# Group norm of four heads: one reciprocal and one root for all, spread back over the partitions by products

## The chip, the cores and the metric

The kernel runs on one core of one Trainium2 chip. The metric is the device time of one execution in microseconds (us), lower is better. The program is a single launch.

## The reference, cut to what matters

Two batches go through the same trunk of two layers: a prompt of 256 tokens and 8 samples of 4 tokens, 288 tokens in all, with a model width of 1024. A layer mixes tokens (retention with four heads of width 128, and a causal depthwise convolution of 31 taps on the other half of the width), and then runs a mixture of 16 experts of which each token uses two. The part that the change touches is the group norm of the retention output, head by head, and the gate behind it:

```
o, s_new = retention(q, k, v, ret_state)           # o: tokens x 4 heads x 128
mu  = mean(o, axis=-1);  var = mean(square(o - mu), axis=-1)
o   = (o - mu) * rsqrt(var + EPS) * g_ret_gn
ret_out = silu(g) * o
mix = concat([ret_out, conv_out]);  x = x + gt1 * (mix @ w_out)
```

## The kernel before, in words

All activations stand feature by token: partitions hold 128 features, the free dimension holds the 288 tokens. `xT` is the residual stream in eight such blocks, `hT` the input of the next matrix product in eight blocks, `ps` the eight banks of PSUM, `ring` twelve slots of 1 MB for weights, `arena` scratch space. Everything is float32, and a product on TensorE is issued as two instructions. Each engine has its own program; they meet by semaphores (`V.name`, waited for with `wait_ge`), and the order on each engine is the order in which the code is written. The body of a layer is a loop that runs twice.

Weights are loaded by SyncE in a fixed order into the ring, four slots to a group. A slot may be loaded again when TensorE has freed it. In the mixer, slots hold in turn the input projection, slabs of the modulation matrix `w_mod` (products with 32 stationary columns in four column groups, `mod_slab`), and the output projection. Behind the mixer come the experts: for each, four slots of gate, of up and of down weights.

The stage of the change, on TensorE: `head_output(h)` makes the four heads, `head_sum(h)` sums each over its 128 partitions by a product with a matrix of ones, VectorE subtracts the mean (`center(h)`, line 1120), ScalarE squares (`square_head`), and `head_squares(h)` sums the squares over the partitions by a product with ones, so that each of the 128 partitions of a PSUM bank holds the same variances of the 288 tokens. Between these stand the first four output blocks' products with the convolution half (`out_block(m, CONV_K)`), then one modulation slab (`mod_slab(1, 2, ...)`, which writes bank 1 and so waits until `var_ready` has reached 3, that is until VectorE has read that bank), a drain, and then the same output blocks with the four retention heads (`RET_K`), which wait for `gn_mixed`, head by head.

On VectorE, for each head: `head_var(h)` scales the variance and adds EPS (line 994) and takes the reciprocal (line 995), both on 128 partitions by 288 tokens; ScalarE takes the root of it (`root_head`); `head_mix(h)` multiplies the centred head with it (line 1138) and then with the gate (line 1139), which already holds silu(g) times the group norm's gain, and writes `hT`. The four heads are interleaved, two ahead.

Behind the output blocks, `add_gated` (lines 1015 to 1021) adds them to the residual; then come the second norm, two or one more modulation slabs, the routing, and the experts.

Of the kernel before, what the change touches and what calls it, by code (L numbers as in the profile page):

```python
# [11 lines left out]
T = SEQ + NS  # L12
P = 128
KC = D // P
TILES = [(0, P), (P, P), (2 * P, NS)]
H, DH = 4, 128
# [4 lines left out]
E, GROUPS, EPG = 16, 4, 4  # L21
# [16 lines left out]
M_SH1, M_SC1, M_GT1, M_SH2, M_SC2, M_GT2 = 0, 8, 16, 24, 32, 40  # L38
# [6 lines left out]

CONST = [("ident", 128), ("tri", 128), ("ones", 128), ("fold", 2 * NC), ("decay", 4 * 128), ("sdecay", 4 * NS),
         ("cos", T), ("sin", T), ("qdec", 4 * (P + NS)), ("kdec", 12), ("smask", B), ("iota", 2 * BLK),
         ("ekey", E), ("gkey", GROUPS), ("valid", 3)]
COFF, _o = {}, 0
for _n, _w in CONST:  # L50
    COFF[_n] = (_o, _w)
# [4 lines left out]
def constants():  # L56

    c = {}
    i = np.arange(P)
    c["ident"] = np.eye(P)  # L60
    c["tri"] = (i[:, None] < i[None, :]).astype(float)
    c["ones"] = np.ones((P, P))
    fold = np.zeros((P, 2, NC))
    for r in range(P):
        if r % 32 < NC:
            fold[r, (r // 32) % 2, r % 32] = 1.0
    c["fold"] = fold.reshape(P, -1)
    scale = DH ** -0.5
    rel = i[None, :] - i[:, None]
    c["decay"] = np.stack([np.where(rel >= 0, np.exp(np.maximum(rel, 0) * g), 0.0) * scale for g in LG], 1).reshape(P, -1)  # L70
    s = np.arange(NS)
    srel = s[None, :] - s[:, None]
    same = (s[None, :] // T_DEC == s[:, None] // T_DEC) & (srel >= 0)
    sd = np.zeros((P, 4, NS))
    for h, g in enumerate(LG):
        sd[:NS, h] = np.where(same, np.exp(np.maximum(srel, 0) * g), 0.0) * scale
    c["sdecay"] = sd.reshape(P, -1)
    half = DH // 2
    inv = (np.float32(10000.0) ** (-np.arange(half, dtype=np.float32) / np.float32(half))).astype(np.float32)
    pos = np.concatenate([np.arange(SEQ), PAST + s % T_DEC]).astype(np.float32)  # L80
    ang = (pos[None, :] * inv[:, None]).astype(np.float32).astype(np.float64)
    c["cos"] = np.concatenate([np.cos(ang), np.cos(ang)], 0)

    c["sin"] = np.concatenate([np.sin(ang), -np.sin(ang)], 0)
    qi = np.concatenate([np.arange(P) + 1, s % T_DEC + 1])
    c["qdec"] = np.broadcast_to(np.stack([np.exp(qi * g) for g in LG]).reshape(1, -1), (P, 4 * (P + NS)))
    kd = np.zeros((P, 3, 4))
    for h, g in enumerate(LG):
        kd[:, 0, h] = kd[:, 1, h] = np.exp((P - 1 - i) * g) * scale
        kd[:NS, 2, h] = np.exp((T_DEC - 1 - s % T_DEC) * g) * scale  # L90
    c["kdec"] = kd.reshape(P, -1)
    sm = np.zeros((P, B))
    sm[s, s // T_DEC] = 1.0
    c["smask"] = sm
    c["iota"] = np.broadcast_to(np.arange(2 * BLK) % BLK, (P, 2 * BLK))
    c["ekey"] = np.broadcast_to(E - np.arange(E), (P, E))
    c["gkey"] = np.broadcast_to(GROUPS - np.arange(GROUPS), (P, GROUPS))
    v = np.ones((P, 3))
    v[NS:, 2] = 0.0
    c["valid"] = v  # L100
    return np.ascontiguousarray(np.concatenate([c[n] for n, _ in CONST], 1).astype(np.float32))
# [14 lines left out]
def hybrid_step_kernel(nc, x_prompt, x_sample, state_ret, state_conv, c_prompt, c_sample, w_mod, b_mod, g_mix_norm,  # L116
# [4 lines left out]
    ALU, ACT, AX = mybir.AluOpType, mybir.ActivationFunctionType, mybir.AxisListType  # L121
    ctx = ExitStack()
    with ctx:
# [6 lines left out]
        hT = sb("hT", [P, KC, T])  # L130
# [20 lines left out]
        ps = ctx.enter_context(nc.psum_tensor("ps", [P, 8, 512], f32))  # L151

        def C(name):
            o, w = COFF[name]
            return cst[:, o:o + w]

        ident = C("ident")
        ones = C("ones")
# [22 lines left out]
        proj = cut("mix", 16, T)  # L181
# [21 lines left out]
        oS = proj[:, 8:12, :]  # L203
        S_a = big[:, :, :].rearrange("p a b -> p (a b)")[:, 0:2 * B * DH]
        S_b = full[:, 0:2 * B * DH]
        gn_rstd, gn_sq = proj[:, 0:4, :], proj[:, 4:8, :]
# [18 lines left out]
        selT = cut("moe", T)  # L225
        assert used["moe"] <= cbt_start

        HEAD_BANK, SUM_BANK, VAR_BANK, OUT_BANK = (4, 5, 2, 0), (3, 7, 4, 5), (1, 2, 0, 3), (7, 4, 5, 6)
        STATE_BANKS = ((0, 1), (2, 3))
        STATE_ORDER = (2, 3, 0, 1)  # L230

# [19 lines left out]
        inproj_done z_sig a_ready proj_copied conv_ready sconv_ready a_trans atok_copied atok_stored hist_stored rot_ready  # L251
        qd_ready ln_sum ln_centered ln_sq ln_var ln_scaled ln_sig mix_conv score_done sc_ready v_trans v_copied
        k_trans kd_ready g_sig st_done s1_copied sf_ready sf_stored Sa_loaded Sb_loaded vmask_ready snew_done
        snew_ready states_stored Sa_stored o_done o_copied gn_sum gn_centered gn_sq gn_var gn_mixed outproj_done x_mid
        norm2_sq norm2_sum h2_ready h2_trans h2_copied logits_done lg_ready ex_ready m_ready pos_done route_ready
        dchain pchain sel0_ready g0_done x0_copied gt0_done sel_ready gathered xrow_copied xg_trans xg_copied
        gate_done up_done sig_done gated h_act trans_done hT_copied selw_ready selT_done selT_copied
# [6 lines left out]
        V = type("Signals", (), S)  # L264
# [105 lines left out]
        def _(pe):  # L370
            def mm(out, lhsT, rhs, start, stop):
                return nc.tensor.matmul(out, lhsT, rhs, start=start, stop=stop, skip_group_check=True)  # L372
# [64 lines left out]
            with pe.Fori(0, L) as l:  # L437
# [125 lines left out]
                def head_squares(h):  # L563
                    pe.wait_ge(V.gn_sq, h + 1)
                    if h == 0:
                        pe.wait_ge(V.var_ready, 2)
                    elif h < 3:
                        pe.wait_ge(V.o_copied, h + 2)
                    mm(ps[:, VAR_BANK[h], 0:T], ones, gn_sq[:, h, :], True, True).then_inc(V.gn_var, 1)

                def out_block(m, ks):
                    for k in ks:
# [32 lines left out]
                pe.wait_ge(V.var_ready, 3)  # L605
                mod_slab(1, 2, layer_load(1))
                pe.drain().then_inc(V.mod2_done, 1)
                for m in range(4):
                    for k in RET_K:
                        if m == 0:  # L610
                            pe.wait_ge(V.gn_mixed, k + 1)
                        last = out_block(m, [k])
                    last.then_inc(V.outproj_done, 1)
                    if m == 0:
                        pe.wait_ge(V.mod2_evac, 3)
                        mod_folds(1, 0, kd[:, 0, :]).then_inc(V.mod2_fold, 1)
# [185 lines left out]
        def _(act):  # L802
# [3 lines left out]
            def root(buf):  # L806

                a(buf, buf, ACT.Sqrt).then_inc(V.rstd_ready, 1)
# [22 lines left out]
            with act.Fori(0, L) as l:  # L831
# [43 lines left out]
                    act.wait_ge(V.gn_centered, h + 1)  # L875
                    a(gn_sq[:, h, :], oS[:, h, :], ACT.Square).then_inc(V.gn_sq, 1)

                def root_head(h):
                    act.wait_ge(V.var_ready, 3 + h)
                    root(gn_rstd[:, h, :])  # L880

                act.wait_ge(V.k_trans, 3)
                act.wait_ge(V.qd_ready, 1)
                act.wait_ge(V.mod2_done, 2)
# [14 lines left out]
                square_head(1)  # L899
                square_head(2)  # L900
                square_head(3)
                for h in range(H):
                    root_head(h)
                act.wait_ge(V.mod2_done, 3)
                a(kd[:, 0, :], ps[:, 1, :]).then_inc(V.mod2_evac, 1)

# [1 line left out]
                for k in range(KC):  # L908
                    act.wait_ge(V.x_mid, k + 1)
                    a(sq2[:, k, :], xT[:, k, :], ACT.Square).then_inc(V.norm2_sq, 1)  # L910
                act.wait_ge(V.var_ready, 3 + H)
                root(stat[:, 1, :])
                act.wait_ge(V.mod2_done, 4)
                a(kd[:, 1, :], ps[:, 6, :]).then_inc(V.mod2_evac, 1)
# [52 lines left out]
        def _(dve):  # L967
# [24 lines left out]
            def inverse_var(ch, dst, src, n):  # L992

                ch.link(v.tensor_scalar(dst, src, 1.0 / n, EPS, ALU.mult, ALU.add))
                v.reciprocal(dst, dst).then_inc(V.var_ready, 1)

            def modulated(ch, bank, sh, sca, nth, done):

                inverse_var(ch, stat[:, 1, :], ps[:, bank, 0:T], D)
                dve.wait_ge(V.rstd_ready, nth)  # L1000
                ch.link(v.tensor_tensor(hT[:, :, :], xT[:, :, :], bc(stat[:, 1, :], KC), ALU.mult))  # L1001
                smp = hT[:, :, SEQ:T].rearrange("p k (b t) -> p k b t", b=B)
                ch.link(v.tensor_tensor(smp, smp, mod[:, sca:sca + KC, 1:NC].unsqueeze(3).to_broadcast([P, KC, B, T_DEC]), ALU.mult))
                v.tensor_tensor(smp, smp, mod[:, sh:sh + KC, 1:NC].unsqueeze(3).to_broadcast([P, KC, B, T_DEC]), ALU.add)
                for k in range(KC):
                    last = v.tensor_scalar(hT[:, k, 0:SEQ], hT[:, k, 0:SEQ], mod[:, sca + k, 0:1], mod[:, sh + k, 0:1],  # L1006
                                           ALU.mult, ALU.add)
                last.then_inc(done, 1)
# [14 lines left out]
            with dve.Fori(0, L) as l:  # L1023
# [104 lines left out]
                        last = v.scalar_tensor_tensor(part, part, CDEC_S[h], ps[:, STATE_BANKS[i % 2][g], :], ALU.mult, ALU.add)  # L1128
                    last.then_inc(V.snew_ready, 1)

                def head_var(h):
                    dve.wait_ge(V.gn_var, h + 1)
                    inverse_var(ch, gn_rstd[:, h, :], ps[:, VAR_BANK[h], 0:T], DH)

                def head_mix(h):

                    dve.wait_ge(V.rstd_ready, 3 + h)
                    ch.link(v.tensor_tensor(oS[:, h, :], oS[:, h, :], gn_rstd[:, h, :], ALU.mult))
                    v.tensor_tensor(hT[:, h, :], oS[:, h, :], proj[:, 12 + h, :], ALU.mult).then_inc(V.gn_mixed, 1)


                dve.wait_ge(V.ln_var, 1)
# [14 lines left out]
                dve.wait_ge(V.mod2_fold, 1)  # L1157
                for j in range(2):
                    add_mod_bias(ps[:, 6, j * 128:j * 128 + KC * NC], 2 + j).then_inc(V.mod2_added, 1)
                head_var(0)  # L1160
                head_var(1)
                head_mix(0)
                head_var(2)
                head_mix(1)
                head_var(3)
                head_mix(2)
                head_mix(3)
                dve.wait_ge(V.mod2_added, 2)
                add_gated(ch, lambda m: OUT_BANK[m % 4], M_GT1, V.outproj_done, V.x_mid, range(4))
                dve.wait_ge(V.mod2_fold, 2)  # L1170
# [2 lines left out]
                ch.link(scale_to_gain(M_SC2, R_GFFN))  # L1173
                add_gated(ch, lambda m: OUT_BANK[m % 4], M_GT1, V.outproj_done, V.x_mid, range(4, KC))
                dve.wait_ge(V.norm2_sum, 1)
                modulated(ch, 7, M_SH2, M_SC2, 3 + H, V.h2_ready)
                sample_state(0)
                sample_state(1)

# [295 lines left out]
```

## Time and profile before

| what | value |
|---|---|
| median of 3 runs | 1601.7 us (1600.15 to 1603.52) |
| profiled execution | 1603.47 us, its span 1601.9 us |
| TensorE products busy | 1500.6 us (94% of the span) |
| VectorE busy | 674.1 us (42%) |
| ScalarE busy | 234.0 us (15%) |
| mean granted TensorE clock | 0.949 |
| HBM read | 495.32 MB, 314 GB/s over the span |

The span is the time from the first to the last instruction in the profile; the time of the execution has a little around it. Busy shares are averages over stages with different limits. Lines are those of the kernel's file; line 372 is the helper that issues every product, line 375 the one that issues transposes, line 804 the one that issues every ScalarE operation, so for these the shape tells which operation it is. The first layer's stage lies at about 204 to 221 us, the second's at 996 to 1011 us.

### The profile page before, as it was taken

To read this page: it belongs to the slowest core of one execution; us is meant where nothing else is said; L and a number is where in the kernel's file an instruction comes from. 1 tells how busy PE (TensorE), PEld (TensorE's weight loads), DVE (VectorE), ACT (ScalarE), POOL (GpSimd) and SP (SyncE) were. 2 spreads that over 40 slices of the span, in tenths; PEclk is the share of its full clock that TensorE was granted. 3 is DMA by queue.
4 is the path that set the end of the run, shared out by engine and by line. 5 is a ranking of instruction groups with operands and counts; after the bars stand their busy time and mean duration, and the time that the engine had idled before them with its cause. 6 is when DMAs were issued, how large, how long until landed. Compare 5 with 4: busy or idle time off the path is not lost.

```text
span 1601.9 us, 19916 instructions
## 1 busy us (share of the span) xinstructions
PE 1500.6 (94%) x7061; PEld 696.5 (43%) x7062; DVE 674.1 (42%) x1955; ACT 234.0 (15%) x371; POOL 105.6 (7%) x146
## 2 busy tenths in 40 slices
PE   5798999999999999999968989989999999999996
PEld 2576775333333323333326768753333332333333
DVE  0279445333433333333331993364333433333333
ACT  2101211011111111111120113111111111111112
POOL 0071002000000000000000711020000000000000
PEclk9899788899999999999988997979999999999998
DMA  9734625999999986799990545089999999989990
GB/s 345 297 118 185 259 106 217 385 409 409 410 410 409 410 313 256 286 411 410 410 400 23 195 138 213 1 309 365 410 410 409 410 410 410 378 341 410 410 409 32
DMA packets 132130, 501.99 MB, mean 313 GB/s; under 512 B 9647, under 2 KB 10071, under 8 KB 131950
## 3 DMA queue, kind: packets, MB, share of 16 engines
q1 hardware_dynamic: 127036, 487.97, 77.5%
q0 software_dynamic: 3392, 11.01, 2.0%
q10 hardware_dynamic: 1666, 2.53, 0.5%
q8 instruction: 23, 0.38, 0.1%
q14 instruction: 13, 0.11, 0.0%
HBM read 495.32 MB, written 7.00 MB: 314 GB/s over the span
## 4 chain that ended last, share of the span: by engine, by line
PE 66%; SPq 15%; DVE 12%; DMA 3%; issue 2%; ACT 1%; PEldq 0%; POOLq 0%; PEld 0%; DVEq 0%; ACTq 0%
PE ps L372 62%; SPq L354 14%; DVE arena L1068 7%; PE ps L375 4%; DMA ring<-in_w_exp_up 2%; DMA arena<-in_w_conv 1%; DVE hT L1001 1%; ACT arena L804 1%; DVE hT L1006 0%; PEldq L786 0%; DVE arena L1079 0%; DVE arena L1080 0%; DVE arena L1078 0%; DVE arena L1077 0%; SPq L357 0%
## 5 line engine op out<-in xcount | busy, mean ns | idle before, releaser
L372 PE MATMUL ps<-ring,arena 128*64 128x512 f32 x3360 | 766.6, 600 | 8.9 <-DMA ring<-in_w_exp_gate 4.1
L372 PEld LDWEIGHTS ps<-ring,arena 128*64 128x64 f32 x3360 | 223.9, 137 | 456.1 <-issue 421.6
L1292 DVE SCALAR_TENSOR_TENSOR xT<-ps,mod,xT 128x256 f32<-128x256 f32 x280 | 134.1, 479 | 416.4 <-PE ps L372 416.4
L372 PE MATMUL ps<-arena 64*128 64x288 f32 (+6 forms) x1276 | 279.2, 499 | 22.7 <-DVE arena L1080 12.6
L372 PE MATMUL ps<-hT,ring 128*128 128x288 f32 x1024 | 257.7, 414 | 19.0 <-DVE hT L1006 18.7
L804 ACT ACTIVATE arena<-ps 128x512 f32<-128x512 f32 (+3 forms) x242 | 131.8, 552 | 947.0 <-PE ps L372 798.7
L372 PEld LDWEIGHTS ps<-hT,ring 128*128 128x128 f32 x1024 | 198.3, 194 | 77.0 <-issue 20.3
L372 PEld LDWEIGHTS ps<-arena 64*128 64x128 f32 (+5 forms) x1276 | 118.2, 183 | 227.8 <-issue 202.1
L1068 DVE SCALAR_TENSOR_TENSOR arena<-arena,wc 128x256 f32<-128x256 f32 x240 | 118.5, 574 | 0.0
L804 ACT ACT_TABLE_LOAD x49 | 62.9, 1283 | 305.5 <-PE ps L372 289.2
L375 PE MATMUL ps<-cst,arena 128*128 128x128 f32 (+5 forms) x501 | 77.3, 288 | 28.7 <-DVE arena L980 13.3
L375 PEld LDWEIGHTS ps<-cst,arena 128*128 128x128 f32 (+5 forms) x501 | 55.7, 144 | 72.9 <-issue 62.3
L1329 DVE COPY arena<-ps 128x512 f32<-128x512 f32 x35 | 24.2, 692 | 87.2 <-PE ps L375 87.2
L1320 DVE TENSOR_TENSOR arena<-ps,arena 128x512 f32<-128x512 f32 x35 | 24.2, 692 | 67.7 <-ACT arena L804 67.7
L1294 DVE TENSOR_TENSOR rtmp<-ps,rtmp 128x32 f32<-128x32 f32 x280 | 50.9, 182 | 0.0
L1327 DVE TENSOR_TENSOR arena<-ps,arena 128x512 f32<-128x512 f32 x35 | 24.2, 692 | 61.9 <-PE ps L372 61.9
L372 PE MATMUL ps<-ring,condT 128*32 128x512 f32 x384 | 47.7, 640 | 0.6 <-issue 0.4
L1399 POOL TENSOR_TENSOR arena<-arena,wc 128x128 f32<-128x128 f32 x62 | 32.7, 561 | 101.6 <-DVE arena L1054 101.1
L1372 POOL DMA_DIRECT2D out<-in_state_conv x2 | 1.1, 541 | 581.1 <-issue 548.5
L1052 DVE TENSOR_TENSOR arena<-ps,arena 128x256 f32<-128x256 f32 x8 | 3.4, 425 | 65.6 <-ACT arena L804 65.6
L372 PE MATMUL ps<-arena,cst 128*128 128x288 f32 x80 | 29.1, 504 | 1.6 <-DVE xT L1021 1.6
L1302 DVE TENSOR_SCALAR arena<-cst,slots,wts 128x128 f32<-128x128 f32 x105 | 30.0, 345 | 0.0
(147 smaller groups left out, 627.5 us busy)
## 6 DMA issues: line engine op xcount, KB each, us to landing
ring<-in_w_exp_gate SPq DMA_DIRECT2D x128, 1024.0 KB, 15.4
ring<-in_w_exp_up SPq DMA_DIRECT2D x128, 1024.0 KB, 17.1
ring<-in_w_exp_down SPq DMA_DIRECT2D x128, 1024.0 KB, 16.0
ring<-in_w_mod SPq DMA_DIRECT2D x48, 1024.0 KB, 8.6
ring<-in_w_in SPq DMA_DIRECT2D x24, 1024.0 KB, 18.4
ring<-in_w_out SPq DMA_DIRECT2D x8, 1024.0 KB, 7.7
big<-in_state_ret POOLq DMA_DIRECT2D x4, 512.0 KB, 10.8
arena<-in_state_ret POOLq DMA_DIRECT2D x4, 512.0 KB, 9.8
```

The source lines that it names most:

```text
L354: sp.dma_start(ring[:, s], exp_v[j][bass.ds(l * E + e, 1), q] .rearrange("a p k c -> (a p) k c")).then_inc(loaded[s], 16)
L372: return nc.tensor.matmul(out, lhsT, rhs, start=start, stop=stop, skip_group_check=True)
L375: return nc.tensor.transpose(out, in_, ident[0:n, 0:n])
L804: return nc.scalar.activation(out, in_, f, **kw)
L1068: ins = v.scalar_tensor_tensor(cT[:, ct, 0:SEQ], src, wcol, cT[:, ct, 0:SEQ], ALU.mult, ALU.add)
L1292: v.scalar_tensor_tensor(xT[:, c, 0:SEQ], ps[:, bank, 0:SEQ], mod[:, M_GT2 + c, 0:1], xT[:, c, 0:SEQ], ALU.mult, ALU.add)
L1294: last = v.tensor_tensor(rtmp[:, c, :], ps[:, bank, SEQ:T], rtmp[:, c, :], ALU.add)
L1302: last = v.tensor_scalar(selw1[:, t, :], iota, slots[:, 1, t:t + 1], wts[:, 1, t:t + 1], ALU.is_equal, ALU.mult)
L1320: v.tensor_tensor(hs, ps[:, 2, :], gs, ALU.mult).then_inc(V.gated, 1)
L1327: v.tensor_tensor(hs, ps[:, 3, :], hs, ALU.mult).then_inc(V.h_act, 1)
L1329: v.tensor_copy(h2T, ps[:, 4, :]).then_inc(V.hT_copied, 1)
L1399: last = gp.tensor_tensor(slot[:, k].rearrange("p c (b t) -> p c b t", b=B), win[:, :, :, tap:tap + T_DEC], wc[:, tap * CT:(tap + 1) * CT] ...
```

## The change

The constants get one more block, `hcol`: seven columns of zeros with a column of ones in the middle. Four columns cut from it at a place that depends on the head are zero but for the head's own. With them as the stationary operand, `head_squares(h)` writes to four rows of one bank, and the four products accumulate, so that row h holds the variances of head h. VectorE scales, and takes the reciprocal of, these four rows once; ScalarE takes one root. While that runs, VectorE multiplies the centred heads with the gate in place (`head_gate`). Then `head_spread(h)` copies row h to all 128 partitions of a bank by a product whose stationary operand is column h of the identity's first four rows, repeated 128 times; the fourth waits for the first head's multiply, since it reuses its bank. `head_mix(h)` multiplies the gated head with that bank and writes `hT`. The spreads stand on TensorE behind the modulation slab's drain and ahead of the return products.

```
-                    elif h < 3:
-                        pe.wait_ge(V.o_copied, h + 2)
-                    mm(ps[:, VAR_BANK[h], 0:T], ones, gn_sq[:, h, :], True, True).then_inc(V.gn_var, 1)
+                    last = mm(ps[0:H, 1, 0:T], C("hcol")[:, H - 1 - h:2 * H - 1 - h], gn_sq[:, h, :], h == 0, h == H - 1)
+                    if h == H - 1:
+                        last.then_inc(V.gn_var, 1)
+
+                def head_spread(h):
+                    if h == H - 1:
+                        pe.wait_ge(V.gn_mixed, 1)
+                    mm(ps[:, SPREAD_BANK[h], 0:T], ident[0:H, h:h + 1].to_broadcast([H, P]), gn_rstd[0:H, 0, :], True, True) \
+                        .then_inc(V.gn_spread, 1)
...
                 pe.wait_ge(V.var_ready, 3)
                 mod_slab(1, 2, layer_load(1))
                 pe.drain().then_inc(V.mod2_done, 1)
+                pe.wait_ge(V.rstd_ready, 3)
+                for h in range(H):
+                    head_spread(h)
...
-                for h in range(H):
-                    root_head(h)
+                act.wait_ge(V.var_ready, 3)
+                root(gn_rstd[0:H, 0, :])
...
-                def head_var(h):
-                    dve.wait_ge(V.gn_var, h + 1)
-                    inverse_var(ch, gn_rstd[:, h, :], ps[:, VAR_BANK[h], 0:T], DH)
+                def head_gate(h):
+                    dve.wait_ge(V.gn_sq, h + 1)
+                    last = v.tensor_tensor(oS[:, h, :], oS[:, h, :], proj[:, 12 + h, :], ALU.mult)
+                    if h == H - 1:
+                        ch.link(last)
 
                 def head_mix(h):
-
-                    dve.wait_ge(V.rstd_ready, 3 + h)
-                    ch.link(v.tensor_tensor(oS[:, h, :], oS[:, h, :], gn_rstd[:, h, :], ALU.mult))
-                    v.tensor_tensor(hT[:, h, :], oS[:, h, :], proj[:, 12 + h, :], ALU.mult).then_inc(V.gn_mixed, 1)
+                    dve.wait_ge(V.gn_spread, h + 1)
+                    v.tensor_tensor(hT[:, h, :], oS[:, h, :], ps[:, SPREAD_BANK[h], 0:T], ALU.mult).then_inc(V.gn_mixed, 1)
...
-                head_var(0)
-                head_var(1)
-                head_mix(0)
-                head_var(2)
-                head_mix(1)
-                head_var(3)
-                head_mix(2)
-                head_mix(3)
+                dve.wait_ge(V.gn_var, 1)
+                inverse_var(ch, gn_rstd[0:H, 0, :], ps[0:H, 1, 0:T], DH)
+                for h in range(H):
+                    head_gate(h)
+                for h in range(H):
+                    head_mix(h)
```

The later counts of `var_ready` and `rstd_ready` become 4 where they were 3 + H.

## Rows read from the trace of the kernel before

**Rows 1.** Page, chain of waits: shares of the span by engine.

```profile
PE 66%; SPq 15%; DVE 12%; DMA 3%; issue 2%; ACT 1%; PEldq 0%; POOLq 0%; PEld 0%; DVEq 0%; ACTq 0%
```

**Rows 2.** Chain of waits, 200 to 224 us: start us, us, what.

```profile
199.83 21.39 PE ps L372 x93
221.21 0.14 issue
```

**Rows 3.** Layer 0's stage: length; busy PE, PEld, DVE, ACT, POOL; clock; DMA; GB/s.

```profile
204.00:221.30 17.30, 17.21 (x77) 10.94 (x76) 13.19 (x19) 3.50 (x6) 3.75 (x2) 0.82 0.08 17
```

**Rows 4.** Timeline, layer 0: start us, us, engine, line, tiles, shape [idle before].

```profile
207.29 3.56 PE L372 MATMUL ps<-hT,ring 128*128 128x288 f32 x8
...
210.69 0.65 PE L372 MATMUL ps<-arena,cst 128*128 128x288 f32 x2
...
218.85 0.46 DVE L1139 TENSOR_TENSOR hT<-arena 128x288 f32<-128x288 f32 x1
...
221.35 2.20 PE L372 MATMUL ps<-hT,ring 128*128 128x288 f32 x8
...
223.66 0.19 DVE L1015 TENSOR_TENSOR rtmp<-ps,mod 128x32 f32<-128x32 f32 x1 [4.35 <-PE ps L372]
```

**Rows 5.** Timeline, layer 1.

```profile
998.87 2.10 PE L372 MATMUL ps<-hT,ring 128*128 128x288 f32 x8
...
1000.81 0.65 PE L372 MATMUL ps<-arena,cst 128*128 128x288 f32 x2
...
1001.29 2.10 PE L372 MATMUL ps<-hT,ring 128*128 128x288 f32 x8
...
1003.23 0.65 PE L372 MATMUL ps<-arena,cst 128*128 128x288 f32 x2
...
1007.69 3.64 PE L372 MATMUL ps<-ring,condT 128*32 128x512 f32 x32
...
1010.58 0.46 DVE L1139 TENSOR_TENSOR hT<-arena 128x288 f32<-128x288 f32 x1
...
1011.46 1.75 PEld L372 LDWEIGHTS ps<-hT,ring 128*128 128x128 f32 x8 [1.04 <-DVE hT L1139]
1011.47 2.20 PE L372 MATMUL ps<-hT,ring 128*128 128x288 f32 x8
```

**Rows 6.** VectorE's instructions grouped by line and shape: busy us, mean ns.

```profile
L995 DVE RECIPROCAL arena<-arena 128x288 f32<-128x288 f32 x8 | 15.6, 1954 | 0.3
...
L1120 DVE SCALAR_TENSOR_TENSOR arena<-ps,arena 128x288 f32<-128x288 f32 x8 | 3.7, 458 | 37.8 <-PE ps L372 37.8
...
L994 DVE TENSOR_SCALAR arena<-ps 128x288 f32<-128x288 f32 x8 | 3.5, 438 | 0.4 <-PE ps L372 0.4
...
L1138 DVE TENSOR_TENSOR arena<-arena 128x288 f32<-128x288 f32 x8 | 3.3, 410 | 0.0
```

**Rows 7.** SyncE's first weight loads behind layer 0's stage: start us, us, loads.

```profile
256.26 4.02 SPq L324 DMA_DIRECT2D ring<-in_w_mod  x4
```

**Rows 8.** Stretches of both layers' expert stages, columns as in rows 3.

```profile
412.00:555.00 143.00, 140.72 (x667) 46.44 (x665) 49.64 (x168) 18.36 (x25) 0.00 (x0) 1.00 1.03 410
...
1086.00:1096.00 10.00, 10.00 (x46) 2.88 (x42) 3.25 (x14) 1.37 (x2) 0.00 (x0) 0.93 0.79 263
```

**Rows 9.** State products and the clock behind them; the kernel's last transposes.

```profile
250.68 3.70 PE L372 MATMUL ps<-arena 32*128 32x512 f32 x8
...
252.50:254.50 2.00, 2.00 (x9) 0.71 (x11) 1.49 (x2) 0.44 (x1) 1.76 (x1) 1.00 0.00 0
254.50:256.50 2.00, 2.00 (x12) 0.43 (x8) 2.00 (x1) 0.00 (x0) 2.00 (x2) 0.52 0.00 0
...
258.00:260.00 2.00, 1.64 (x16) 0.26 (x8) 1.97 (x4) 0.24 (x1) 0.80 (x1) 1.00 0.95 328
...
1597.63 1.27 PE L375 MATMUL ps<-cst,hT 128*32 128x128 f32 x5
...
1599.50:1601.50 2.00, 0.00 (x0) 0.00 (x0) 0.00 (x0) 0.03 (x1) 0.00 (x0) 1.00 0.54 166
```

More of the change, by code:

```diff
@@ L47 @@
          ("cos", T), ("sin", T), ("qdec", 4 * (P + NS)), ("kdec", 12), ("smask", B), ("iota", 2 * BLK),
-         ("ekey", E), ("gkey", GROUPS), ("valid", 3)]
+         ("hcol", 2 * H - 1), ("ekey", E), ("gkey", GROUPS), ("valid", 3)]
 COFF, _o = {}, 0
@@ L95, in constants @@
     c["iota"] = np.broadcast_to(np.arange(2 * BLK) % BLK, (P, 2 * BLK))
+    c["hcol"] = np.broadcast_to(np.arange(2 * H - 1) == H - 1, (P, 2 * H - 1)).astype(float)
     c["ekey"] = np.broadcast_to(E - np.arange(E), (P, E))
@@ L226, in hybrid_step_kernel @@
         assert used["moe"] <= cbt_start
-        HEAD_BANK, SUM_BANK, VAR_BANK, OUT_BANK = (4, 5, 2, 0), (3, 7, 4, 5), (1, 2, 0, 3), (7, 4, 5, 6)
+        HEAD_BANK, SUM_BANK, SPREAD_BANK, OUT_BANK = (4, 5, 2, 0), (3, 7, 4, 5), (2, 0, 3, 2), (7, 4, 5, 6)
         STATE_BANKS = ((0, 1), (2, 3))
@@ L253, in hybrid_step_kernel @@
         k_trans kd_ready g_sig st_done s1_copied sf_ready sf_stored Sa_loaded Sb_loaded vmask_ready snew_done
-        snew_ready states_stored Sa_stored o_done o_copied gn_sum gn_centered gn_sq gn_var gn_mixed outproj_done x_mid
+        snew_ready states_stored Sa_stored o_done o_copied gn_sum gn_centered gn_sq gn_var gn_spread gn_mixed outproj_done x_mid
         norm2_sq norm2_sum h2_ready h2_trans h2_copied logits_done lg_ready ex_ready m_ready pos_done route_ready
@@ L876, in square_head @@
                     a(gn_sq[:, h, :], oS[:, h, :], ACT.Square).then_inc(V.gn_sq, 1)
-                def root_head(h):
-                    act.wait_ge(V.var_ready, 3 + h)
-                    root(gn_rstd[:, h, :])
                 act.wait_ge(V.k_trans, 3)
@@ L910, in _ @@
                     a(sq2[:, k, :], xT[:, k, :], ACT.Square).then_inc(V.norm2_sq, 1)
-                act.wait_ge(V.var_ready, 3 + H)
+                act.wait_ge(V.var_ready, 4)
                 root(stat[:, 1, :])
@@ L1175, in _ @@
                 dve.wait_ge(V.norm2_sum, 1)
-                modulated(ch, 7, M_SH2, M_SC2, 3 + H, V.h2_ready)
+                modulated(ch, 7, M_SH2, M_SC2, 4, V.h2_ready)
                 sample_state(0)
```

## The prediction

> **What bounds the kernel now.** I read the chain of waits first. It is two thirds TensorE, with a share for SyncE's weight issues and one for VectorE [rows 1]. Those shares mix stages, so the question is what the chain passes through where the group norm stands. It is TensorE alone: from 199.83 us to the restart at 221.35 us there is one piece of products, a 0.14 us gap, and products again [rows 2]. The busy times say the same: TensorE is busy 17.21 of layer 0's 17.30 us [rows 3]. VectorE is busy 13.19 us of them, and that is what the change cuts.
>
> Next I compared the two engines where they meet, at the first return product (`out_block(0, [0])`, line 372). In layer 0 VectorE's last multiply of the old chain (line 1139) ends at 218.85 + 0.46 = 219.31 us, while TensorE is in the modulation slab (`mod_slab(1, 2, ...)`) until 221.21 us [rows 2, 4]. In layer 1 the multiply ends at 1010.58 + 0.46 = 1011.04 us and the slab at 1007.69 + 3.64 = 1011.33 us [rows 5]. The weight load in layer 1 names VectorE as its releaser, but products restart 0.14 us behind the slab in both layers (221.35 and 1011.47 us), so the slab and its drain decide. VectorE is early by 1.9 us and by 0.3 us. The four reciprocals are hidden; cutting them pays nothing here.
>
> **The change part by part.** The sum is made against the profiled execution, 1603.47 us: a span of 1601.9 us and 1.57 us around it. It lies 1.77 us above the median of 1601.7 us.
>
> *VectorE.* Three of four scalings (line 994, 0.438 us) and reciprocals (line 995, 1.954 us) go: 3 x 2.39 = 7.2 us a layer [rows 6]. No row shows them on four partitions; between nothing and the old price I take the old price. Eight multiplies stay eight. All of it was off the chain, so I put the gain at nothing; its bound is the 0.14 us gap per layer.
>
> *The wait that moves.* `var_ready` 3, which TensorE awaits ahead of the slab, now comes after the last squares product instead of the first. In layer 1 that product ends at 1003.23 + 0.65 = 1003.88 us; 0.11 us of handover, 0.44 and 1.95 us make 1006.4 us, and the slab starts at 1007.69 us [rows 5, 6]. Between that product and the slab stand the same two output blocks in layer 0. Cover is 1.3 us in each layer. If it were gone, slab, spreads and return products would all be late by the difference. VectorE's four gate multiplies (4 x 0.41 us [rows 6]) and, beside them, ScalarE's one root then end by 1008.3 us, under the slab.
>
> *Squares.* Still four products of 288 columns, two instructions each, with four stationary columns instead of 128. In layer 1 the two later ones take 1001.29 - 1000.81 = 0.48 us each in the stream [rows 5]. I keep that price. Above I see no cost. Below, the nearest narrow products are the slab's, 32 columns in four column groups side by side: 32 instructions in 3.64 us, 0.114 us each [rows 5], where 512 columns one behind the other would take about four times that. If squares overlapped so, they would save at most 4 x 0.36 = 1.5 us a layer; they all stand in one column group between full-width neighbours, so I take zero.
>
> *Spreads.* New: four products of 288 columns, eight instructions, on TensorE between the slab's drain and the first return product, where nothing runs beside them on the bounding engine. `out_block(0)` is eight instructions of the same length and takes 1000.81 - 998.87 = 1.94 us [rows 5]. That is the lower end. Stationary rows are four; the nearest row, the state products on 32 rows, takes 3.70 us for eight of 512 columns [rows 9], so 2.08 us for eight of 288, against 2.10 us for a full block: the same rate. The upper end is the lower clock, at which an instruction takes twice as long, 3.9 us; layer 0's `out_block(0)`, most of it at that clock, took 210.69 - 207.29 = 3.40 us [rows 4]. I take 1.94 us, from the row of the same length and, to either side, the same clock.
>
> Their weight loads I put under the products: in the return block an instruction takes 0.24 us and its load 1.75 / 8 = 0.22 us, and the block holds no room for both in turn [rows 5]. The Trainium skill ("TensorE: Matmul & The Clock Gate", Part 3, "The mechanism") says that a load overlaps a running product only when their row groups differ; the four spreads share theirs. By that rule the sum would be the one of the third rival below. The trace disagrees for full-height products, which share all row groups; no row shows it for four-row ones behind each other but the state products, at full rate too.
>
> *The wait inside.* The fourth spread reuses bank 2 and waits for VectorE's first multiply. First spread: 0.65 us like a lone squares product; handover 0.11 us (a block ends at 221.35 + 2.20 = 223.55, VectorE starts at 223.66 us [rows 4]); multiply 0.46 us (line 1120 reads PSUM in 458 ns [rows 6]); 0.11 us back, as an estimate from the same row: 1.33 us, against 3 x 0.485 = 1.46 us of spreads. It is met; with its weight load behind the wait I allow 0.15 us. Behind it on TensorE stand the return products, on VectorE nothing. Return product k needs multiply k + 1: the last is ready the same 1.33 us after the fourth spread starts, product 3 comes 4 x 0.485 = 1.94 us after it. Met.
>
> *Does the delay arrive?* Behind the stage, weight loads saturate the DMA engines (410 GB/s) and could swallow a late TensorE. But the stream starts at 256.26 us from slots that TensorE frees after the return products, and in layer 1 it falls to 263 GB/s while the second expert's loads wait for TensorE [rows 7, 8]. Start and stream shift together. Nothing is absorbed.
>
> Sum: 1.94 + 0.15 = 2.1 us a layer, two layers, +4.2 us; 1607.7 us against the profiled execution, 1605.9 us on the median's footing.
>
> **Rivals.**
>
> *Clock.* The granted clock was 1.00 to 254.5 us, then 0.52, nearly all at TensorE's lower level (1.2 of 2.4 GHz), and 1.00 again by 258 us. Ahead of the fall stood the eight 32-row state products with TensorE busy throughout [rows 9]. Four-row spreads could do the same to what follows: there it was low for at most 258.0 - 254.5 = 3.5 us, of which half is lost: 1.7 us a layer, 3.4 us for both. For it: that row. Against: there the narrow products stood unbroken for 3.70 us, here for about 2 us, between a full slab and full return products. Narrow squares ahead of `out_block(0)` might also hold the clock's rise back by as much. Against: at the end of the kernel it rose right behind transposes with 32 stationary columns [rows 9]. Time: +4.2 + 1.7 to 3.4, about 1608.6 us.
> The same page of the Trainium skill ("TensorE: Matmul & The Clock Gate", Part 1, "What's actually happening") has the clock follow how busy TensorE is. By that rule the spreads lose nothing and +4.2 us stands; the fall at 254.5 us, without an idle TensorE, speaks against it.
>
> *Absorbed (the other side: not slower).* The expert stretch 412 to 555 us runs at the pace of the weight stream, 410 GB/s [rows 8]. If that stream, and not TensorE's release of slots at 256 us and in layer 1's dip, fixes the experts' end, the 2.1 us vanish there. For: the stream holds that rate for 143 us. Against: its start. It decides from the point at which the first load behind 256 us comes no later than before. One layer absorbed: +2.1 us, 1603.8 us; both: 1601.7 us.
>
> *Loads in the open.* If the spreads' eight weight loads are not drawn under the products, each adds its 0.22 us: 1.75 us a layer, +7.7 us in all, 1609.4 us. For it: these are the only products of the kernel with four rows and a stationary operand of one repeated column. Against: full rate for full-height and 32-row products [rows 5, 9]. By the Trainium skill's rule on row groups, named above, this is what would happen.
>
> *The squares overlap after all:* -3 us of the sum, +1.2 us, 1602.9 us.
>
> **How the numbers follow.** Forecast 0.58, clock 0.17, absorbed 0.12, loads in the open 0.07, squares 0.06. A change within 0.2% (3.2 us) cannot be told from none. Of the forecast's 0.58, 0.10 falls inside that bound by run-to-run spread (1600.15 to 1603.52 us). With absorbed and squares, and 0.04 of those two handed to faster, same is 0.24; 0.02 more for something unforeseen makes faster 0.06; slower is 0.70. The range runs from one layer absorbed or squares overlapped, less noise (1602.5 us), to half-clock spreads (1605.9 - 4.2 + 7.8 + noise, 1610.5 us).
>
> **What would show it.** Behind the slab eight 288-column instructions in about 1.94 us, then return products at some 2.1 us from the drain; one reciprocal in the stage, ended before the slab starts; VectorE idle ahead of each spread multiply; clock 1.00 from the squares to the return products; the first weight issue behind the stage and the first expert 2.1 us later, counted from the slab. Wrong if the return products start less than 1.5 us or more than 3 us behind the slab, if the clock falls within 5 us of the spreads, or if the experts' end does not move with their start.

## The result, and the profile after

The changed kernel takes 1609.18 us, the median of 5 runs (1607.43 to 1610.08), against 1601.43 us (1599.05 to 1603.52) for 5 runs of the kernel before beside them. The ratio is 1.0047 [1.0033, 1.0062]: 7.5 us slower, 5.3 to 9.9 us. The forecast was 4.2 us slower; direction and range held, the size was too small. The profiled execution took 1609.36 us, 5.9 us more than the one of before.

The page of the changed kernel: its span, and the busy time of each engine.

```profile
span 1607.6 us, 19928 instructions
PE 1507.8 (94%) x7077; PEld 697.5 (43%) x7078; DVE 660.4 (41%) x1943; ACT 231.4 (14%) x365; POOL 105.6 (7%) x146
```

VectorE lost 674.1 - 660.4 = 13.7 us of work and TensorE gained 7.2 us; the time followed TensorE. The chain of waits of the changed kernel, around layer 0's stage (start us, us, what):

```profile
194.98 27.35 PE ps L373 x116
222.33 0.14 issue
222.46 12.75 PE ps L373 x55
```

As in [rows 2], it is products, a gap of 0.14 us, and products. The same stage in the changed kernel's timeline (columns as in [rows 4]; products are now line 373). A stationary operand of 128*4 marks the squares, one of 4*128 the spreads, and the products of 18 columns are the folds of the modulation slabs, which open and close the stage:

```profile
201.28 3.44 PE L373 MATMUL ps<-cst,arena 128*128 128x18 f32 x16
...
207.81 3.57 PE L373 MATMUL ps<-hT,ring 128*128 128x288 f32 x8
211.31 0.65 PE L373 MATMUL ps<-arena,cst 128*4 128x288 f32 x2
...
214.72 0.45 DVE L1000 TENSOR_SCALAR arena<-ps 4x288 f32<-4x288 f32 x1 [8.08 <-PE ps L373]
215.20 1.94 DVE L1001 RECIPROCAL arena<-arena 4x288 f32<-4x288 f32 x1
217.07 1.48 DVE L1139 TENSOR_TENSOR arena<-arena 128x288 f32<-128x288 f32 x4
...
218.69 3.64 PE L373 MATMUL ps<-ring,condT 128*32 128x512 f32 x32
...
222.46 2.20 PE L373 MATMUL ps<-arena,cst 4*128 4x288 f32 x8
...
224.59 2.21 PE L373 MATMUL ps<-hT,ring 128*128 128x288 f32 x8
226.63 0.96 PE L373 MATMUL ps<-cst,arena 128*128 128x18 f32 x8
```

The spreads start 0.14 us behind the slab, and the return products 224.59 - 222.46 = 2.13 us behind them. The one reciprocal ends at 215.20 + 1.94 = 217.14 us and the slab starts at 218.69 us. Now layer 1, products alone:

```profile
993.86 3.44 PE L373 MATMUL ps<-cst,arena 128*128 128x18 f32 x16
...
1000.39 3.24 PE L373 MATMUL ps<-hT,ring 128*128 128x288 f32 x8
1003.55 0.65 PE L373 MATMUL ps<-arena,cst 128*4 128x288 f32 x2
1004.13 2.21 PE L373 MATMUL ps<-hT,ring 128*128 128x288 f32 x8
1006.27 0.65 PE L373 MATMUL ps<-arena,cst 128*4 128x288 f32 x2
...
1010.92 3.64 PE L373 MATMUL ps<-ring,condT 128*32 128x512 f32 x32
1014.70 2.20 PE L373 MATMUL ps<-arena,cst 4*128 4x288 f32 x8
1016.83 2.21 PE L373 MATMUL ps<-hT,ring 128*128 128x288 f32 x8
1018.87 0.96 PE L373 MATMUL ps<-cst,arena 128*128 128x18 f32 x8
```

Take differences of starts and lay them beside [rows 5]. The spreads again cost 2.13 us (1016.83 - 1014.70). A squares product takes 1004.13 - 1003.55 = 0.58 us where it took 0.48, and the output block behind it 1006.27 - 1004.13 = 2.14 us where it took 1.94: 0.30 us more for one run of squares between output blocks. The first output block took 3.16 us instead of 1.94. The clock is part of that. Stretches of the changed kernel (columns as in [rows 3]):

```profile
1000.00:1002.00 2.00, 2.00 (x5) 1.19 (x5) 0.00 (x0) 0.71 (x1) 1.14 (x1) 0.50 0.00 0
1002.00:1004.00 2.00, 2.00 (x8) 1.01 (x6) 0.00 (x0) 0.00 (x0) 0.00 (x0) 0.87 0.00 0
```

The clock was at its lower level (0.50) up to 1002.5 us: at 0.87 a quarter of the second stretch was still low. That is 8.6 us behind the start of the folds. In the kernel before, the same reckoning on

```profile
998.00:1000.00 2.00, 2.00 (x8) 1.53 (x7) 1.74 (x3) 1.57 (x2) 2.00 (x2) 0.82 0.00 0
```

puts the rise at 998.7 us, 6.0 us behind its folds.

To count the stage as a whole, take the time from the start of the folds to the first product behind the return block (8 products of 18 columns): 201.28 to 226.63 us in layer 0 of the changed kernel. In the kernel before, the lines are, with the slab between them:

```profile
201.00 3.44 PE L372 MATMUL ps<-cst,arena 128*128 128x18 f32 x16
...
217.57 3.64 PE L372 MATMUL ps<-ring,condT 128*32 128x512 f32 x32
...
223.39 0.96 PE L372 MATMUL ps<-cst,arena 128*128 128x18 f32 x8
```

```profile
992.73 3.44 PE L372 MATMUL ps<-cst,arena 128*128 128x18 f32 x16
...
1013.51 0.96 PE L372 MATMUL ps<-cst,arena 128*128 128x18 f32 x8
```

The table has it for the profiled executions, in us; the kernels are those of the experiments. The last column is the timed ratio, with its interval, times 1602 us, less 1602.

```
kernel                       layer 0  layer 1  both less before   timed against before
before                        22.39    20.78
after                         25.35    25.01        +7.2          +7.5 (5.3 to 9.9)
after, once more              25.28    25.10        +7.2          +6.7 (4.8 to 8.7)
after, wide squares           26.12    22.92        +5.9          +8.0 (5.6 to 10.4)
  the same, once more         26.05    22.95        +5.8          +4.8 (3.0 to 6.7)
before + four-row spreads     26.16    23.06        +6.0          +6.4 (4.3 to 8.3)
after, full-row spreads       23.59    23.59        +4.0          +5.6 (3.7 to 7.5)
after, both wide              24.11    22.74        +3.7          +2.9 (1.4 to 4.2)
before + 16 full products     29.99    28.79       +15.6          +15.9 (11.2 to 20.3)
before, bf16 squares          21.02    21.18        -1.0          -3.7 (-6.1 to -1.1)
before + 24 four-row products 45.50    42.14       +44.5          +52.1 (one run)
```

The stage's own difference is what the timed runs show, within their intervals but for bf16 by a tenth. The last line has one run and no interval: it lies 7.6 us above its stages, whose lower clock goes on behind them. The +7.2 us of the change are 2 x 2.13 us of spreads, the narrow squares, and the clock. In layer 0 the slab starts 17.40 us behind the folds where it started at 16.57: 0.83 us for three runs of narrow squares. In layer 1 it is 17.06 against 14.96, 2.10 us. Some 0.85 us of that are taken as squares, as in layer 0, and 1.25 us are left for the late clock; full-row spreads, below, bear the split out.

### The profile page after: what moved, and what is told of

It reads as the page before. It is cut to its first block, busy times and chain, and to the rows that moved or that the text cites. A ratio compares the mean times of both kernels' runs of the same rounds, so it can differ in the third digit from the quotient of the medians.

```text
span 1607.6 us, 19928 instructions
## 1 busy us (share of the span) xinstructions
PE 1507.8 (94%) x7077; PEld 697.5 (43%) x7078; DVE 660.4 (41%) x1943; ACT 231.4 (14%) x365; POOL 105.6 (7%) x146
## 4 chain that ended last, share of the span: by engine, by line
PE 65%; SPq 15%; DVE 12%; DMA 3%; issue 2%; ACT 1%; POOLq 0%; PEldq 0%; PEld 0%; DVEq 0%; ACTq 0%
PE ps L373 61%; SPq L355 14%; DVE arena L1074 7%; PE ps L376 4%; DMA ring<-in_w_exp_up 2%; DMA arena<-in_w_conv 1%; DVE hT L1007 1%; DVE hT L1012 1%; ACT arena L814 0%; DVE stat L1001 0%; DVE arena L1085 0%; DVE arena L1086 0%; DVE arena L1084 0%; DVE arena L1083 0%; DVE hT L1009 0%
## 5 line engine op out<-in xcount | busy, mean ns | idle before, releaser
L373 PE MATMUL ps<-hT,ring 128*128 128x288 f32 x1024 | 258.7, 415 | 18.7 <-DVE hT L1012 18.7
L373 PE MATMUL ps<-arena,cst 128*128 128x288 f32 (+2 forms) x96 | 33.9, 490 | 1.9 <-DVE xT L1027 1.6
## 6 DMA issues: line engine op xcount, KB each, us to landing
ring<-in_w_exp_down SPq DMA_DIRECT2D x128, 1024.0 KB, 15.9
```

## Experiments

**The changed kernel again.** The same kernel, timed and profiled a second time, on the chip of the first runs of the next kernels.

> The changed kernel as it is, on the chip of the next three, so that they can be set against it. All theories: about 1.0047 of the kernel before (+7.5 us, 5.3 to 9.9).

Measured: 1607.3 us (6 runs), 1.0042 [1.003, 1.0054]. The stage repeats to 0.1 us, the late rise of the clock in layer 1 among it.

**Wide squares in the changed kernel**: the squares product gets 128 stationary columns, 127 of them zero.

```diff
-mm(ps[0:H, 1, 0:T], C("hcol")[:, H - 1 - h:2 * H - 1 - h], gn_sq[:, h, :], ...)
+mm(ps[:, 1, 0:T], C("hcol")[:, H - 1 - h:P + H - 1 - h], gn_sq[:, h, :], ...)
...
```

(Cut; `hcol` gets more columns of zeros.)

> The changed kernel with the squares' stationary operand 128 columns wide again (ones in column h, zeros elsewhere), so that all products from the heads to the slab have one stationary shape. Width theory (each run of four-column products between 128-column ones costs about 0.29 us, three runs a layer): out_block(1) starts 0.48 us behind the squares product instead of 0.58, takes 1.94 us instead of 2.14, and the time falls by 1.7 us, to +5.7 us over before. Clock theory (narrow squares hold the clock's rise back): falls by 2 to 3.5 us more, to about +3. Spreads theory (the spreads themselves cost 3.7 us a layer): no change, +7.5.

Measured: 1608.91 us (6 runs), 1.005 [1.0035, 1.0065]. A second set of runs:

> Wide squares with four-row spreads once more, since its first interval was wide (+5.6 to +10.4). Width and clock theories together: +4.2 us of spreads, and 1.7 us for each layer in which the clock falls behind the spreads: +4.2 to +7.6. Spreads theory: +7.5.

Measured: 1606.62 us (12 runs), 1.003 [1.0019, 1.0042]. By time alone nothing is decided; the stage decides. The slab starts 14.97 us behind layer 1's folds, against 14.96 before and 17.06 in the changed kernel, and layer 1's whole stage is 2.14 us longer than before, the spreads alone. In layer 0, where the clock rises as late in all three, the slab starts 16.57 us behind the folds, as before, and not 17.40. So the squares' extra time is the narrow stationary operand's. (The second profile has 16.42 and 15.01 us.) In layer 0 the gain was lost again, and the timeline and stretches of this kernel show where:

```profile
222.04 2.20 PE L373 MATMUL ps<-arena,cst 4*128 4x288 f32 x8
224.17 3.86 PE L373 MATMUL ps<-hT,ring 128*128 128x288 f32 x8
```

```profile
222.00:224.00 2.00, 1.96 (x8) 1.40 (x8) 1.08 (x3) 0.60 (x1) 0.00 (x0) 1.00 1.00 381
224.00:226.00 2.00, 2.00 (x6) 1.34 (x6) 0.70 (x2) 0.00 (x0) 0.00 (x0) 0.64 1.02 420
```

Right behind the spreads the clock fell, with TensorE busy since they began, and the return block took 3.65 us instead of 2.04.

**Four-row spreads alone**, added to the kernel before, their results read by nobody.

```diff
 pe.drain().then_inc(V.mod2_done, 1)
+pe.wait_ge(V.rstd_ready, 3)
+pe.wait_ge(V.var_ready, 2 + H)
+for h in range(H):
+    mm(ps[:, (2, 0, 3, 2)[h], 0:T], ident[0:H, h:h + 1].to_broadcast([H, P]), gn_rstd[0:H, 0, :], True, True)
```

> The kernel before with four spread products added behind the slab's drain, whose results nobody reads; everything else as before. Forecast and width theory: return products 2.1 us later behind the slab, +4.2 us over before. Spreads theory: +7.5. Absorbed theory (the weight stream swallows a late TensorE): +0 to +2.

Measured: 1606.28 us (6 runs), 1.004 [1.0027, 1.0052]. Layer 1's stage grew by 2.28 us, layer 0's by 3.77 us. The stretches of this kernel in layer 0, with the spreads from 220.48 to 222.58 us:

```profile
220.00:222.00 2.00, 1.71 (x10) 1.22 (x7) 0.00 (x0) 0.60 (x1) 0.00 (x0) 1.00 0.99 381
222.00:224.00 2.00, 2.00 (x6) 1.30 (x5) 0.00 (x0) 0.00 (x0) 0.00 (x0) 0.67 1.02 410
```

The same fall, without any narrow square, and with all of VectorE's old work kept. Against the kernel with wide squares, which has the same spreads and the relief, layer 1's stage is 2.28 - 2.14 = 0.14 us longer, and no more than that can be the relief's worth there. The fall came in layer 0 of all three profiles with four-row spreads and wide squares, in no layer 1, and in neither profile of the changed kernel: in three of ten stages. What picks those three is not shown.

**Both wide**: the spreads read 128 rows (the sums and their inverse roots are taken on all partitions, and the zeros of the identity's column take out all but one).

```diff
-mm(ps[:, SPREAD_BANK[h], 0:T], ident[0:H, h:h + 1].to_broadcast([H, P]), gn_rstd[0:H, 0, :], True, True)
+mm(ps[:, SPREAD_BANK[h], 0:T], ident[:, h:h + 1].to_broadcast([P, P]), gn_rstd[:, 0, :], True, True)
-inverse_var(ch, gn_rstd[0:H, 0, :], ps[0:H, 1, 0:T], DH)
+inverse_var(ch, gn_rstd[:, 0, :], ps[:, 1, 0:T], DH)
...
```

(Cut; the root is taken on all partitions too, and the squares are those of the wide squares.)

> The changed kernel with wide squares as in the run before last and also with 128 stationary rows in the spreads (the identity's column h on all partitions, the root on all partitions). Width theory, if it holds for rows as for columns: spreads to return products 1.94 us instead of 2.13, so 0.4 us below the kernel with wide squares alone, +5.3 us over before. If rows don't matter: the same as that one. Clock theory with rows (four-row spreads let the clock fall): more than 1 us below it.

Measured: 1603.99 us (12 runs), 1.0018 [1.0009, 1.0026]. The timeline of this kernel in layer 0:

```profile
219.90 2.20 PE L373 MATMUL ps<-arena,cst 128*128 128x288 f32 x8
221.94 2.10 PE L373 MATMUL ps<-hT,ring 128*128 128x288 f32 x8
```

Layer 1's stage is 1.96 us longer than before, eight instructions at the full rate, and behind the spreads the clock stays up: the return block follows with 8 instructions in 1.94 us. That is the cheapest form of the change tried, and its interval lies below those of the changed kernel.

**Full-row spreads, narrow squares kept.** The spread's edit above, without the wide squares.

> The changed kernel with 128 stationary rows in the spreads (the identity's column h on all partitions) and its four-column squares kept. Of the run with both operands wide (+2.9 us over before) it leaves out the wide squares. Clock theory with rows: the gain of that run over the changed kernel (some 4 us) comes from the spreads' rows: here about +4.5 us (4.2 us of spreads and 1.7 us of narrow squares less 0.4 us for the row change that goes, less the clock that the four-row spreads cost). If it comes from the squares: no change, +7. Clock 1.00 behind the spreads in both layers by the first.

Measured: 1608.08 us (11 runs), 1.0035 [1.0023, 1.0047]. The interval (+3.7 to +7.5 us) holds both theories' times, so again the stage has to speak. The clock is at 1.00 behind the spreads in both layers. Layer 1's stage is 2.81 us longer than before: 1.94 of spreads and 0.87 of squares, as its slab starts 15.83 us behind the folds against 14.96, with the clock rising 6.1 us behind them, as before. Layer 0's is only 1.20 us longer, because there, too, the clock rose 6.1 us behind its folds, where it rose 9.2 us behind them before. With the same narrow squares the clock thus rises early here and late in layer 1 of the changed kernel.

**Does a narrow operand hold the clock back?** Twelve products more, read by nobody, behind the folds and at the lower clock, with 4 or with 128 stationary columns.

```diff
+pe.wait_ge(V.var_ready, 2)
+for i in range(12):
+    mm(ps[0:H, 1, 0:T], ones[:, 0:H], C("cos"), True, True)   # the other: ps[:, 1, 0:T], ones
```

> The kernel before with twelve more products of 288 columns, stationary operand four columns of ones, right behind the folds, where the clock is at its lower level; nobody reads them. If four-column products hold the clock back, it stays low through all twelve (about 0.96 us each, 11.5 us) and rises only behind the wide ones. If columns don't matter, it rises while they run, about 3 to 7 us after the first.

> The same with the stationary operand 128 columns wide, as a control: the clock rises while they run, about 3 to 7 us after the first, by both.

Measured: 1610.02 and 1610.12 us, one run each. A stretch and the products of the narrow one:

```profile
209.00:210.00 1.00, 1.00 (x5) 0.34 (x4) 0.00 (x0) 0.00 (x0) 0.00 (x0) 0.86 0.00 0
```

```profile
203.47 8.83 PE L372 MATMUL ps<-cst 128*4 128x288 f32 x24
```

and of the wide one:

```profile
209.00:210.00 1.00, 1.00 (x5) 0.77 (x5) 0.00 (x0) 0.00 (x0) 0.00 (x0) 1.00 0.00 0
```

```profile
203.25 8.88 PE L372 MATMUL ps<-cst 128*128 128x288 f32 x24
```

By these stretches the clock rises at 209.3 us in the narrow run and by 209.0 us in the wide one, less than 6 us behind their first product and long before their last, and 24 instructions take as long in either. Four columns are here neither slower nor bad for the clock; what costs is the change between narrow and wide, which this kernel has once a layer (its stage is 0.2 us longer than the wide one's) and the changed kernel three times.

**Many four-row products.** 24 of them behind the slab, read by nobody.

```diff
 pe.drain().then_inc(V.mod2_done, 1)
+pe.wait_ge(V.rstd_ready, 3)
+pe.wait_ge(V.var_ready, 2 + H)
+for i in range(24):
+    mm(ps[:, (2, 0, 3)[i % 3], 0:T], ident[0:H, 0:1].to_broadcast([H, P]), gn_rstd[0:H, 0, :], True, True)
```

> The kernel before with twenty-four products of 288 columns and four stationary rows behind the slab's drain, at the clock's upper level; nobody reads them. Clock theory with rows: the clock falls while they run, in both layers, though TensorE is never idle, and the last of them take about 0.48 us an instruction instead of 0.24. If rows don't matter: 24 x 0.485 = 11.6 us a layer at 1.00.

Measured: 1654.68 us in one run, 52 us above the kernel before (1602.56 us). Its timeline in layer 0, and then its stretches:

```profile
221.32 21.06 PE L372 MATMUL ps<-arena,cst 4*128 4x288 f32 x48 [0.29 <-issue]
242.31 4.21 PE L372 MATMUL ps<-hT,ring 128*128 128x288 f32 x8
```

```profile
223.00:225.00 2.00, 2.00 (x8) 1.39 (x7) 0.00 (x0) 0.00 (x0) 0.00 (x0) 0.67 1.01 414
225.00:242.00 17.00, 17.00 (x37) 11.54 (x35) 0.00 (x0) 0.00 (x0) 0.00 (x0) 0.50 0.35 141
242.00:248.00 6.00, 6.00 (x18) 4.54 (x17) 0.68 (x3) 0.44 (x1) 0.00 (x0) 0.50 0.00 0
```

At the full rate of [rows 5], 1.94 / 8 = 0.2425 us for one, the 48 instructions would take 11.6 us; they took 21.0. The clock fell between 223 and 225 us, some 2 us after they began, stayed at the lower level for as long as they ran, with TensorE busy all of 17 us, and for 6 us and more of full-row products behind them. Layer 1 does the same (19.2 us for its 48). This is the half of the clock rival that holds. Sixteen products on 128 rows in the same place, in the next experiment, leave the clock at 1.00.

**Does a delay arrive?** 16 full-row, full-width products behind the slab, read by nobody.

```diff
...
+for i in range(16):
+    mm(ps[:, (2, 0, 3)[i % 3], 0:T], ones, gn_rstd[:, 0, :], True, True)
```

(Cut; the two waits are those of the experiment above.)

> The kernel before with sixteen products of 288 columns, 128 rows and 128 columns, behind the slab's drain; nobody reads them. They cost TensorE 16 x 0.485 = 7.8 us a layer. If a delay there arrives in full: +15.5 us. Absorbed theory (the weight stream swallows it): +8 us or less. The clock stays at 1.00 behind them.

Measured: 1615.78 us (4 runs), 1.0099 [1.007, 1.0127]: +15.9 us (11.2 to 20.3). The timeline of this kernel, and SyncE's first weight issue behind the stage:

```profile
219.03 8.00 PE L372 MATMUL ps<-arena,cst 128*128 128x288 f32 x32 [0.29 <-issue]
226.86 2.10 PE L372 MATMUL ps<-hT,ring 128*128 128x288 f32 x8
```

```profile
260.96 2.94 SPq L324 DMA_DIRECT2D ring<-in_w_mod  x4
```

The stages grew by 15.6 us and that arrives. Counted from the folds of layer 0, the weights start at 62.2 us instead of 55.3: 6.9 us later, where the stage grew by 7.6. Neither layer swallows a delay: the lower end of the interval lies above the 7.8 us that one absorbing layer would leave. Nor does the way from one stage to the next shrink when a stage grows: from the end of layer 0's stage to layer 1's folds it is 769.3 us in the kernel before, 767.7 with the fill, whose stage is 7.6 us longer, and 767.1 with bf16 squares, whose stage is 1.4 us shorter.

**bf16 squares in the kernel before**: squares rounded to bf16, a bf16 ones operand, so that each sum is one instruction instead of two.

```diff
-mm(ps[:, VAR_BANK[h], 0:T], ones, gn_sq[:, h, :], True, True)
+mm(ps[:, VAR_BANK[h], 0:T], ones_b[:, :], gn_sqb[:, h, :], True, True)
...
```

(Cut; ScalarE writes the squares to `gn_sqb`, and VectorE fills `ones_b` once.)

> The kernel before with the squares of the heads rounded to bf16 and summed with ones in bf16: one instruction of 288 columns for a head instead of two, four heads a layer. If TensorE's time is what this stage costs: 0.36 us less a head, 1.5 us a layer at the upper clock and up to 2.2 with two of them at the lower one, less some 0.3 us for changes of operand: -2.5 to -4 us. If VectorE's chain binds instead: no change.

Measured: 1597.98 us (11 runs), 0.9977 [0.9962, 0.9993], 1.1 to 6.1 us faster than the kernel before: the version that beats both. Its timeline in layer 0:

```profile
208.75 0.29 PE L374 MATMUL ps<-gn_sqb,ones_b 128*128 128x288 bf16 x1
208.87 2.10 PE L374 MATMUL ps<-hT,ring 128*128 128x288 f32 x8
210.81 0.29 PE L374 MATMUL ps<-gn_sqb,ones_b 128*128 128x288 bf16 x1
```

A square costs 0.12 us in the stream (208.87 - 208.75) instead of 0.48, so three quarters of it go: 4 x 0.36 = 1.4 us a layer at the upper clock. Layer 0's stage is 1.37 us shorter. Layer 1's is 0.40 us longer, since there the clock rose only 9.2 us behind the folds, against 6.0 before.

## Why the prediction came out as it did

**The spreads: right in size, in part by luck.** 1.94 + 0.15 us were forecast for the four and their wait, and 2.13 us came in both layers. The fourth spread's wait cost nothing that shows: four such products that wait for nothing between them took 2.10 us. What is over 1.94 us is the change to four rows and back, since with both operands wide layer 1's stage grew by 1.96 us. The 0.15 us allowed for the wait came as something else.

**The wait that moves: right.** The cover was put at 1.3 us; the inverse ended 218.69 - 217.14 = 1.55 us ahead of the slab in layer 0. The price for four partitions was rightly that for 128 (1954 ns in [rows 6]):

```profile
L1001 DVE RECIPROCAL arena<-arena 4x288 f32<-4x288 f32 x2 | 3.9, 1941 | 0.1
```

**VectorE: right.** 13.7 us less of its work bought nothing beyond the 0.14 us a layer that the prediction gave as its bound.

**Squares: the mis-sized term.** The step said "I keep that price. Above I see no cost." The narrow products do keep their price among themselves, as the 24 in a row show. But each run of them between full-width blocks costs about 0.3 us: 0.10 in the squares product and 0.20 in the block behind it, up to the next run. Three runs a layer make 0.85 us, 1.7 us in all. With wide squares the slab starts 16.57 and 14.97 us behind the folds, as before, which is what shows the cause. The step looked for the instruction's price and not for that of its neighbours. Its rival, that the squares overlap and save 3 us, is refuted by the same rows: 0.58 us for a square, and not less than 0.48.

**Loads in the open: wrong as a rival**, although its +7.7 us is the time that came. Eight four-row instructions in 2.13 us leave 0.27 us for each, and their loads of about 0.18 us cannot stand in turn with products of 0.24 us. The edges are another matter: in layer 1 the squares' first load starts at 1003.55 us, together with its product, as does that of the block behind (1004.13 us), while inside a block a load starts some 0.24 us ahead of its product. The Trainium skill ("TensorE: Matmul & The Clock Gate", Part 3, "The mechanism") states that loads overlap with running products only where row groups differ, though the same section also names a background weight buffer for a load. The four spreads share their row groups and their loads overlap, so the trace disagrees with that "only"; which buffer a load took no run here shows.

**Clock: the half about four rows is shown, the half about narrow squares is not borne out.** The four-row products let the clock fall: after some 2 us of spreads in three stages of ten, and in both layers where 24 of them follow each other. In the changed kernel's profiles the fall did not come, so it is no part of its +7.2 us there. That this rival's +5.9 to +7.6 us holds the measured time is luck.

The late rise in layer 1 is a part of it, 1.25 us. But the kernel before has a late rise too, in its layer 0. In the 26 stages of the thirteen profiles the clock rose either 6.0 to 6.2 us behind the start of the folds (nine stages) or 8.6 to 9.3 us behind it (seventeen). In the nine the folds had begun 17.68 to 17.92 us after the clock last fell, in the seventeen 17.98 to 18.67 us. In layer 1 these are the stretches with that fall, of the kernel before and of the changed one:

```profile
974.00:976.00 2.00, 2.00 (x12) 1.81 (x13) 0.52 (x1) 1.95 (x3) 0.00 (x0) 0.70 1.00 379
```

```profile
974.00:976.00 2.00, 2.00 (x16) 1.78 (x15) 1.33 (x1) 1.15 (x2) 0.00 (x0) 0.80 0.99 352
```

They put it at 974.8 and 975.2 us, and the folds come 17.9 and 18.7 us later. Both the fall and the folds lie ahead of the layer's squares, and either kind of rise stands with narrow squares and with wide ones; so the shape of that layer's squares does not make the rise late. Why the folds come sooner or later after that fall is not shown, so the 1.25 us are a part of the two profiled executions and not shown to be a cost of the change. Without them the account is 6.0 us, which both timed intervals of the changed kernel hold as well.

The same page of the Trainium skill (Part 1, "What's actually happening") ties the clock to how busy TensorE is; 17.00 busy us of 17.00 at 0.50 behind four-row products disagree, if busy is read as the profile counts it.

**Absorbed: wrong as a rival.** The forecast had it that nothing is absorbed, and the fill of 15.6 us arrived. In the profiled execution of the changed kernel the first weight issue came only 2.6 us later, though the return products were 3.24 us late:

```profile
258.89 2.94 SPq L325 DMA_DIRECT2D ring<-in_w_mod  x4
```

The fall of the clock behind the state products [rows 9] did not come in that execution, as its stretches show:

```profile
258.00:260.00 2.00, 2.00 (x24) 0.65 (x20) 2.00 (x1) 0.00 (x0) 2.00 (x1) 1.00 0.11 16
```

There the state products had just ended (257.55 us), and the clock is at 1.00. By the prediction's own reckoning the missing fall is worth up to 1.7 us. From layer 0's stage to layer 1's folds the changed kernel took 767.2 us against 769.3, and so the profiled pair differs by 5.9 us where its stages lost 7.2. Such falls further on differ from kernel to kernel; the timed runs do not show them as a gain.

So the account of the profiles is 4.25 (forecast 4.2) + 1.7 (forecast 0) + 1.25 of a later clock = 7.2 us, against 7.5 us (5.3 to 9.9) timed. The spreads and the squares are shown by experiments; the clock's part is seen and its cause is open. What the change was to relieve was hidden, and each part of it that costs lies on TensorE.

## What to carry to other kernels

Where one engine sets the stage, as here, relief for another pays nothing and the replacement's cost is added in full, even four short products. Keep the operand's shape when products are put into a stream: here zeros up to 128 rows and columns cost nothing, avoided the change of shape, and no fall of the clock followed them. What shortens the stream is fewer instructions (bf16 where precision allows it).

## What was not expected of the hardware

- Twenty-four products in a row with four stationary rows let the granted clock fall to the lower level while TensorE was busy (21.0 us for 48 instructions, which make 11.6 us at the full rate); twelve with four stationary columns did not hold back its rise (8.8 us for 24 instructions, as for wide ones).
- Going from 128 to 4 stationary columns and back cost about 0.3 us at the upper clock, although a four-column load itself is shorter than a full one (0.08 against 0.19 us in the changed kernel).
- A bf16 product of 288 columns took 0.12 us in a stream, a quarter of the fp32 product's 0.48.
